# The triangular inverse of a gated DeltaNet chunk in 32-column blocks on four 32x32 array tiles

## What was changed

The inverse is now made only up to 32x32 blocks with 32-column matrices. `blocks`, `t` and `x` hold, for each head, 32 columns a partition: the four diagonal 32x32 blocks (two of each direction) stand on four groups of 32 partitions. A product is 32 matmuls of 32x32, on the four diagonal 32x32 tiles of the array, instead of 16 of 64x64. There are 4 joins in place of 5, each with all three products. The last doubling is written apart: `side` and `across`, 16 matmuls each on two tiles off the diagonal, two negating copies of 32 partitions on ScalarE between them, four copies of 32 partitions on ScalarE that spread `blocks` into the 64-column `u`, and two copies on VectorE that put the off-diagonal block there. The masks shrink to 32 columns; the first masked product on VectorE goes in four parts of 32 partitions. The rest of the delta rule keeps its 64x64 matmuls.

```diff
-        levels.append(np.where(half[:, None] == 0, f, g))
-        if 1 <= s < LEVELS - 1:
-            levelst.append(np.where(half[:, None] == 0, g, f))
-    out["levels"] = np.stack(levels, 1).reshape(P, LEVELS * CH)
-    out["levelst"] = np.stack(levelst, 1).reshape(P, (LEVELS - 2) * CH)
+        if s < LEVELS - 1:
+            own = (i % CH // QR)[:, None] * QR + np.arange(QR)[None, :]
+            levels.append(np.take_along_axis(np.where(half[:, None] == 0, f, g), own, 1))
+            if s >= 1:
+                levelst.append(np.take_along_axis(np.where(half[:, None] == 0, g, f), own, 1))
+    out["levels"] = np.stack(levels, 1).reshape(P, (LEVELS - 1) * QR)
+    out["levelst"] = np.stack(levelst, 1).reshape(P, (LEVELS - 2) * QR)
+    out["own"] = np.concatenate([np.eye(QR)] * 4)
...
-JOINS = LEVELS - 1
+QUADS = tuple(slice(q * QR, (q + 1) * QR) for q in range(4))
+JOINS = LEVELS - 2
 START = 1
 
 
 
-INV = 1 + 2 * JOINS
+
+INV = 1 + 2 * JOINS + 2
...
+            self.blocks, self.t, self.x = (buf(at, NH, QR) for at in (D_BLOCKS, D_T, D_X))
...
+    ORDER = ((0, 1), (3, 2))
+
+    def half_of(q):
+        return slice(q % 2 * QR, (q % 2 + 1) * QR)
...
+            def per_block(bank, left, right):
+
+                for h in range(NH):
+                    for q, rows in enumerate(QUADS):
+                        mm = pe.matmul(bank[rows, h * QR:(h + 1) * QR], left(rows, h, q), right(rows, h, q),
+                                       start=True, stop=True, tile_position=(q * QR, q * QR))
+                return mm
+
+            def block(buf):
+                return lambda rows, h, q: buf[rows, h, :]
+
+            def block_unit(rows, h, q):
+                return ident[rows, q * QR:(q + 1) * QR]
+
             def invert(st, it, n):
                 s, b = st.s, st.banks
                 if n == 0:
-                    pe.wait_ge(s["u0"], it * 2 + 2)
-                    per_direction(b[2], st.u, unit).then_inc(s["t0"], 1)
+                    pe.wait_ge(s["u0"], it * 5 + 5)
+                    per_block(b[2], block(st.blocks), block_unit).then_inc(s["t0"], 1)
+                    return
+                if n > 2 * JOINS:
+                    across(st, it, n)
                     return
                 j = (n - 1) // 2
                 if n % 2:
                     if j == 0:
                         pe.wait_ge(s["t0out"], it + 1)
                     else:
-                        pe.wait_ge(s["tjoin"], it * (JOINS - 1) + j)
-                    per_direction(b[0], st.ma[:, :, 1, :], of(st.t)).then_inc(s["x"], 1)
+                        pe.wait_ge(s["tjoin"], it * JOINS + j)
+                    per_block(b[0], lambda rows, h, q: st.ma[rows, h, 1, half_of(q)],
+                              block(st.t)).then_inc(s["x"], 1)
                     return
-                pe.wait_ge(s["xout"], it * JOINS + j + 1)
+                pe.wait_ge(s["xout"], it * (JOINS + 1) + j + 1)
                 if j == 0:
                     pe.wait_ge(s["qg"], it + 1)
                 else:
                     pe.wait_ge(s["ujoin"], it * JOINS + j)
-                if j < JOINS - 1:
-                    per_direction(b[2], st.u, of(st.x)).then_inc(s["tt"], 1)
-                per_direction(b[1], st.x, of(st.u)).then_inc(s["uu"], 1)
+                per_block(b[2], block(st.blocks), block(st.x)).then_inc(s["tt"], 1)
+                per_block(b[1], block(st.x), block(st.blocks)).then_inc(s["uu"], 1)
+
+            def across(st, it, n):
+
+                s, b = st.s, st.banks
+                if n == INV - 2:
+                    pe.wait_ge(s["tjoin"], it * JOINS + JOINS)
+                else:
+                    pe.wait_ge(s["xout"], it * (JOINS + 1) + JOINS + 1)
+                    pe.wait_ge(s["ujoin"], it * JOINS + JOINS)
+                for h in range(NH):
+                    for early, late in ORDER:
+                        c = slice(h * QR, (h + 1) * QR)
+                        if n == INV - 2:
+                            rows = QUADS[early]
+                            mm = pe.matmul(b[0][QUADS[late], c], st.ma[rows, h, 1, half_of(late)], st.t[rows, h, :],
+                                           start=True, stop=True, tile_position=(early * QR, late * QR))
+                        else:
+                            rows = QUADS[late]
+                            mm = pe.matmul(b[2][QUADS[early], c], st.x[rows, h, :], st.blocks[rows, h, :],
+                                           start=True, stop=True, tile_position=(late * QR, early * QR))
+                mm.then_inc(s["side" if n == INV - 2 else "across"], 1)
 
             def weights(st, it):
-                pe.wait_ge(st.s["ujoin"], it * JOINS + JOINS)
+                pe.wait_ge(st.s["acrossout"], it * 2 + 2)
+                pe.wait_ge(st.s["whole"], it * 4 + 4)
                 pe.wait_ge(st.s["kg"], it * 2 + 2)
...
             def invert(st, it, n):
                 if n == 0:
                     act.wait_ge(st.s["t0"], it + 1)
-                    act.activation(flat(st.t), st.banks[2][:, :], ACT.Copy).then_inc(st.s["t0out"], 1)
+                    act.activation(flat(st.t), st.banks[2][:, 0:NH * QR], ACT.Copy).then_inc(st.s["t0out"], 1)
+                elif n == INV - 2:
+                    act.wait_ge(st.s["side"], it + 1)
+                    for _, late in ORDER:
+                        rows = QUADS[late]
+                        ins = act.activation(flat(st.x[rows]), st.banks[0][rows, 0:NH * QR], ACT.Copy, scale=-1.0)
+                    ins.then_inc(st.s["xout"], 1)
                 elif n % 2:
                     act.wait_ge(st.s["x"], it * JOINS + (n + 1) // 2)
-                    act.activation(flat(st.x), st.banks[0][:, :], ACT.Copy, scale=-1.0).then_inc(st.s["xout"], 1)
+                    act.activation(flat(st.x), st.banks[0][:, 0:NH * QR], ACT.Copy, scale=-1.0).then_inc(st.s["xout"], 1)
+                elif n == INV - 1:
+
+                    act.wait_ge(st.s["ujoin"], it * JOINS + JOINS)
+                    act.wait_ge(st.s["new"], it + START)
+                    for q, rows in enumerate(QUADS):
+                        act.activation(st.u[rows, :, half_of(q)], st.blocks[rows], ACT.Copy).then_inc(st.s["whole"], 1)
...
-                mask = levels[:, 0:CH].unsqueeze(1).to_broadcast([P, NH, CH])
-                dve.scalar_tensor_tensor(st.u, st.ma[:, :, 1, :], -1.0, mask, ALU.mult, ALU.mult).then_inc(s["u0"], 1)
-                dve.wait_ge(s["u0"], it * 2 + 1)
-                dve.tensor_tensor(st.u, st.u, fold.unsqueeze(1).to_broadcast([P, NH, CH]), ALU.add).then_inc(s["u0"], 1)
+                for q, rows in enumerate(QUADS):
+                    mask = levels[rows, 0:QR].unsqueeze(1).to_broadcast([QR, NH, QR])
+                    dve.scalar_tensor_tensor(st.blocks[rows], st.ma[rows, :, 1, half_of(q)], -1.0, mask, ALU.mult,
+                                             ALU.mult).then_inc(s["u0"], 1)
+                dve.wait_ge(s["u0"], it * 5 + 4)
+                dve.tensor_tensor(st.blocks, st.blocks, unit_own.unsqueeze(1).to_broadcast([P, NH, QR]),
+                                  ALU.add).then_inc(s["u0"], 1)
...
-                    return of[:, at * CH:(at + 1) * CH].bitcast(U32).unsqueeze(1).to_broadcast([P, NH, CH])
-
-                if j < JOINS - 1:
-                    dve.wait_ge(s["tt"], it * (JOINS - 1) + j + 1)
-                    dve.sem_inc(s_turn, 1)
-                    dve.copy_predicated(st.t, mask(levelst, j), by_head(st.banks[2])).then_inc(s["tjoin"], 1)
+                    return of[:, at * QR:(at + 1) * QR].bitcast(U32).unsqueeze(1).to_broadcast([P, NH, QR])
+
+                dve.wait_ge(s["tt"], it * JOINS + j + 1)
+                dve.sem_inc(s_turn, 1)
+                dve.copy_predicated(st.t, mask(levelst, j), by_block(st.banks[2])).then_inc(s["tjoin"], 1)
                 dve.wait_ge(s["uu"], it * JOINS + j + 1)
                 dve.sem_inc(s_turn, 1)
-                dve.copy_predicated(st.u, mask(levels, j + 1), by_head(st.banks[1])).then_inc(s["ujoin"], 1)
+                dve.copy_predicated(st.blocks, mask(levels, j + 1), by_block(st.banks[1])).then_inc(s["ujoin"], 1)
+
+            def last_join(n, it):
+                st = streams[n]
+                dve.wait_ge(st.s["across"], it + 1)
+                dve.wait_ge(st.s["uzero"], 1)
+                for early, late in ORDER:
+                    rows = QUADS[early]
+                    dve.tensor_copy(st.u[rows, :, half_of(late)], by_block(st.banks[2])[rows]).then_inc(st.s["acrossout"], 1)
...
+                last_join(0, it)
                 join(1, it, JOINS - 1)
+                last_join(1, it)
```

More of the change, by code:

```diff
@@ L49 @@
 LEVELS = 6
+QR = 32
 EPS = 1e-6
@@ L111 @@
 for _k, _w in (("ident", P), ("fold", CH), ("after", P), ("upto", P), ("uptoc", CH), ("halves", P),
-               ("levels", LEVELS * CH), ("levelst", (LEVELS - 2) * CH), ("window", 3 * WC), ("slots", T), ("experts", NE),
```

(23 more changed lines are left out.)

## The computation

```python
D_MODEL, SEQ, HEAD_DIM, DN_CHUNK, N_HEADS_DN = 1024, 512, 64, 64, 8

def gated_delta_rule_chunked(q, k, v, g, beta):
    B, H, S, dk = q.shape
    n = S // DN_CHUNK
    q = chunks(q * dk ** -0.5)
    k, v, g, beta = chunks(k), chunks(v), chunks(g), chunks(beta)
    g_cum = jnp.cumsum(g, axis=-1)
    ...
    k_beta = k * beta[..., None]
    m = jnp.where(strict, jnp.einsum("bhnid,bhnjd->bhnij", k_beta, k) * decay, 0.0)
    eye = jnp.eye(DN_CHUNK, dtype=q.dtype)
    t_inv = lax.linalg.triangular_solve(m + eye, jnp.broadcast_to(eye, m.shape), left_side=True,
                                        lower=True, unit_diagonal=True)
    u = jnp.einsum("bhnij,bhnje->bhnie", t_inv, v * beta[..., None])
    w = jnp.einsum("bhnij,bhnjd->bhnid", t_inv, k_beta * jnp.exp(g_cum)[..., None])
    attn = jnp.where(incl, jnp.einsum("bhnid,bhnjd->bhnij", q, k) * decay, 0.0)
    ...
    def step(state, xs):
        q_c, k_c, u_c, w_c, a_c, gl_c = xs
        v_new = u_c - jnp.einsum("bhcd,bhde->bhce", w_c, state)
        o_c = jnp.einsum("bhcd,bhde->bhce", q_c, state) + jnp.einsum("bhij,bhje->bhie", a_c, v_new)
        state = state * jnp.exp(gl_c)[..., None, None] + jnp.einsum("bhcd,bhce->bhde", k_c, v_new)
        return state, o_c
    ...

def token_mixer(h, ...):
    proj = h @ w_in                       # then convolution, heads, norms
    ...
    o_f = gated_delta_rule_chunked(qa, ka, va, g_f, beta_f)
    o_b = flip(gated_delta_rule_chunked(flip(qa), flip(ka), flip(va), flip(g_b), flip(beta_b)))
    ...
    o_na = neighbourhood_attention(...)
    return jnp.concatenate([o_dn, o_na.astype(h.dtype)], axis=-1) @ w_out

def reference(x, c, ...):
    ada = jax.nn.silu(c) @ w_ada[l] + b_ada[l]
    ...
    y = token_mixer(rmsnorm(x, ...) * (1.0 + sc1) + sh1, ...)
    x = x + gt1 * rmsnorm(y, g_post_mix[l])
    y = hierarchical_moe(rmsnorm(x, ...) * (1.0 + sc2) + sh2, ...)   # 32 experts of 3 x 2 MB of weights
    return x + gt2 * rmsnorm(y, g_post_ffn[l])
```

## The kernel as it stood

| what | value |
|---|---|
| median of 3 runs | 1170.67 us |
| the profiled execution | 1173.11 us |
| its span in the trace | 1171.1 us |
| TensorE matmuls busy (PE) | 951.3 us, 81% |
| VectorE busy | 442.3 us, 38% |
| ScalarE busy | 282.1 us, 24% |
| matmuls of the line in `per_direction` (L956), left operand in the upper half of memory | 2304 records, 76.9 us, 219 ns each |
| mean granted clock of TensorE | 0.906 |

### Its profile

The page is one execution under the profiler, slowest core; times in us unless marked ns, Lnnn a source line. Parts: engine busy times, 40 slices in busy tenths (PEclk is TensorE's granted clock), DMA queues, the critical chain, the costliest instruction groups (busy, mean ns, idle before and its releaser), DMA issues. The chain is left out here.

```text
span 1171.1 us, 32200 instructions
## 1 busy us (share of the span) xinstructions
PE 951.3 (81%) x13664; PEld 620.9 (53%) x13665; DVE 442.3 (38%) x841; ACT 282.1 (24%) x544; POOL 179.7 (15%) x149
## 2 busy tenths in 40 slices
PE   3799999958799999999966956999999966677640
PEld 0477776535598998964543522555555533333220
DVE  1679824887456465513553100111111110000005
ACT  2222121127522222221131201222222211111003
POOL 0434441250302040010001000000000000000014
PEclk8799999988899999989986978999999988878785
DMA  9745446100200000055056999997898999999945
GB/s 350 272 159 188 155 144 215 55 0 1 79 4 4 4 3 4 4 227 205 1 216 245 404 408 407 408 406 309 298 383 307 405 405 409 408 407 407 407 169 210
DMA packets 83645, 266.21 MB, mean 227 GB/s; under 512 B 9392, under 2 KB 9648, under 8 KB 83312
## 3 DMA queue, kind: packets, MB, share of 16 engines
q1 hardware_dynamic: 75792, 254.74, 56.2%
q0 software_dynamic: 7776, 10.30, 2.7%
HBM read 256.83 MB, written 8.13 MB: 226 GB/s over the span
## 5 line engine op out<-in xcount | busy, mean ns | idle before, releaser
L1861 PE MATMUL bank<-upper 128*32 128x256 f32 x1984 | 136.1, 435 | 60.0 <-DMA upper<-in_w_up 56.3
L379 PE MATMUL bank<-parts 128*128 128x512 f32 x672 | 160.8, 398 | 7.7 <-ACT upper L474 7.7
L379 PEld LDWEIGHTS bank<-parts 128*128 128x128 f32 x672 | 126.9, 190 | 40.9 <-ACT upper L474 7.9
L1861 PEld LDWEIGHTS bank<-upper 128*32 128x32 f32 x1984 | 71.5, 125 | 122.8 <-issue 85.6
L1910 POOL DMA_DIRECT2D rows<-upper x46 | 32.0, 695 | 482.8 <-DVE upper L1966 280.3
L1844 PE MATMUL bank<-upper 128*32 128x256 f32 x1504 | 101.1, 388 | 4.6 <-DVE upper L1950 4.6
L1861 PE MATMUL bank<-lower,upper 128*32 128x256 f32 x960 | 68.3, 448 | 34.2 <-DMA lower<-in_w_up 29.5
L353 POOL TENSOR_TENSOR parts<-upper,parts 128x1024 fp32r<-128x1024 f32 x28 | 70.5, 2521 | 150.5 <-DVE parts L544 150.5
L1926 ACT ACTIVATE upper<-bank 128x128 f32<-128x128 f32 x46 | 12.7, 277 | 325.6 <-PE bank L1861 325.6
L1960 DVE TENSOR_TENSOR upper<-upper,bank 128x128 f32<-128x128 f32 x46 | 13.2, 287 | 196.5 <-ACT upper L1926 196.5
L956 PE MATMUL bank<-upper 64*64 64x64 f32 x2304 | 76.9, 219 | 3.5 <-ACT upper L1133 2.8
(11 more groups left out here) (296 smaller groups left out, 1134.0 us busy)
## 6 DMA issues: line engine op xcount, KB each, us to landing
lower<-in_w_down SPq DMA_DIRECT2D x22, 2048.0 KB, 24.5
upper<-in_w_up SPq DMA_DIRECT2D x21, 2048.0 KB, 23.8
upper<-in_w_gate SPq DMA_DIRECT2D x21, 2048.0 KB, 23.0
upper<-in_w_ada SPq DMA_DIRECT2D x12, 2048.0 KB, 12.4
lower<-in_w_gate SPq DMA_DIRECT2D x11, 2048.0 KB, 23.1
lower<-in_w_up SPq DMA_DIRECT2D x11, 2048.0 KB, 24.3
upper<-in_w_down SPq DMA_DIRECT2D x10, 2048.0 KB, 24.1
upper<-in_w_in SPq DMA_DIRECT2D x7, 2048.0 KB, 11.9
```

The source lines that it names most:

```text
L379: mm = pe.matmul(out, left, right[:, c, :], start=(c == 0 and i == 0), stop=(c == KC - 1 and i == 2))
L1861: mm = pe.matmul(psGU[strip, 0:2 * HQ], xT[:, c % (XQ // P), c // (XQ // P), :], gate_up[j][:, :, c, q * HQ:(q + 1) * HQ], start=(c == 0), ...
```

## Measured

The edit cost 7.1% of the run time.

The changed kernel took 1254.88 us (median of 4 runs, 1250.53 to 1259.66) against 1171.43 us before, a ratio of 1.071, 95% interval 1.0677 to 1.0744: 83 us slower. The forecast was 1143 us. Every profile shows one execution, and that of the 64x64 kernel with split matmuls (the first experiment) shows its slow one, 1339.65 us, where its other four took 1298.82 to 1305.95 us.

What follows compares the result with a forecast made beforehand. Prediction: TensorE bounds the delta rule; shorter inverse products save 41 us, 12 to 14 us come back for waits, copies and tile-size changes, net 28 us: 1143 us, range 1130 to 1184.

Steps and rivals of the forecast that it cites:

- That TensorE bounds the delta rule: Delta rule: TensorE matmuls busy 48.69 of 50 us at full clock, so shorter products shorten the stage.
- The size of a product on four tiles: Inverse's products as 32x32 matmuls on four tiles: 0.6 us each, 9 ns a record, against 0.93 us before.
- the saving of 5.2 us a chunk, 41 us: Chunk's inverse: 14.0 us for 15 products before, 8.8 us after; 5.2 us less for each of 8 chunks, 41 us.
- The 12 to 14 us that were to be given back: Delta rule: 3 us on each of 4 iterations for less-covered copy waits, last doubling's copies and changes between tile sizes.
- the 28 us of the forecast: Whole kernel: net gain of 28 us, the 41 us saving less the 12 to 14 us given back.
- The way to the other side: TensorE's records or instructions no faster than 16 ns: 64-record product 1.03 us, chunk's inverse 14.5, kernel about 1185 us; slower 0.28.

Runs made afterwards that it cites:

- the first experiment: The kernel before, with each of the inverse's 64x64 matmuls issued as two of 32 columns with the same weights: 1303.04 us against 1170.85, ratio 1.1122.

## Afterwards

### Why the prediction was wrong

The main cause: the change halves the array's time for a product by making it of twice as many instructions, and TensorE's instructions came no faster than one page of 256 about every 3.5 us. The delta rule went from 46 pages to 71, and from 192.5 to 277.3 us. With the same 32x32 tiles, copies and waits but half the inverse's matmuls (each for two heads, the odd heads' inverses left out) it had 44 pages and took 188.7 us; with each matmul cut in two it had 123 pages and took 469.0 us; with twice the columns in the same instructions it still had 71 and took 276.2 us. In the changed kernel TensorE stood idle for 71.3 us ahead of its new matmuls with no engine to wait for, in 46 gaps.

- **That TensorE bounds the delta rule was right as far as it went.** In the kernel before it was busy for 48.69 us of the 50 from 350 us on. What that did not say by itself is that a second limit lay close behind: the same 50 us have 1539 matmul records and 1536 weight loads, 3075 instructions, 12.0 pages, one every 4.2 us, and the closest two pages in that trace were 3.41 us apart. There was about a sixth of room, and the change asks for 6656 instructions more in the stage (208 matmuls a chunk, 4 instructions each, 8 chunks), 26 pages (25 more were counted in the window). At 3.5 us each 26 are 91 us; the stage grew by 84.8.
- **The size of a product on four tiles was right.** 0.6 us was forecast for 32 matmuls of 32x32, and their 64 records start in 0.64 us at the full clock when they are there, 10 ns each. It is also without effect: with twice the columns 177 records took 2.73 us in place of about 1.8, and the kernel took 1254.03 us, as the changed kernel does without that edit.
- **The step that failed is the saving of 5.2 us a chunk, 41 us.** It took a chunk's inverse from 14.0 us to 8.8 us, 13 products at 0.6 us and two at 0.5. It priced a product at its burst speed, 9 ns a record, over a stage that runs at it without a pause, and had no term for the delivery of twice as many instructions. Bursts go at 10 ns a record, but 128 records take about 3.5 us to be delivered, 27 ns a record, and a run of pages averages more. The 12 to 14 us that were to be given back for shorter cover and the last doubling are not what was lost: with those in place and half the matmuls the stage took 188.7 us. But that is only 3.8 us less than before the change, with fewer pages than it had, so even there the 28 us of the forecast were not to be seen; 18.1 us of gaps for instructions were left in it.
- **The way to the other side named the right suspect with a wrong size.** It had instructions not arriving faster than 16 ns a record, the rate at which the stage's output matmuls start (64 records in 1.02 us), and 1185 us. But 64 records in about 1 us are half a page, read from what had been delivered already; a rate of delivery is read over several pages. With 27 ns a record a product of 64 costs 1.75 us. So the range ended at 1184 us, just short of even this rival's 1185, where the time was 1254.88.
- **The clock.** The stage's mean granted clock fell from 0.99 to 0.67, a mix of its two levels, 1.2 and 2.4 GHz. It looks like the cause and is not: with twice the columns in the same instructions, and nearly the same pauses (61.0 us in place of 71.3), it was 0.92 and the time the same. While every page of the new matmuls is waited for, a slower array only fills the wait.

The Trainium skill has the unit: "Advanced Engine Details and Errata", section ISA Cache, gives a line of 16KB, 256 instructions, and only two lines; the packets of 16384 bytes and the gaps after each 128 records with their loads agree. "Runtime: NRT & Kernel Launch", section Instruction fetch mechanics, calls the cost of crossing such a block mostly hidden. Here it was not: the gap was 1.4 to 1.7 us in 3.5, and the measurement decides.

Why pages are 3.5 us apart shows in part. In the changed kernel the next page's packet starts 1.14 us after TensorE has resumed (median of 46 gaps), takes 1.04 us, and TensorE resumes 1.36 us after its end: 3.54 us, a round trip for one page at a time. With each matmul cut in two the same two medians are 1.14 and 1.38 us. So a page that TensorE uses up in 1.3 or 1.9 us is waited for, and one that lasts 3.9 us is not. What stays open is what the 1.14 and the 1.36 us consist of.

Open in part is also the kernel before with each of its inverse's 64x64 matmuls split into two of 32 columns: it took 1303.04 us, 132 more than unsplit. Its 76 pages at the 3.93 us that it needed for one at the full clock would be 299 us, 106 more than 192.5. In the one execution with a profile, of 1339.65 us, 50 us of the stage ran at the lower clock at 53 ns a record in place of 31; how much of the other 26 us that is, no trace shows.

### What to carry to other kernels

Before splitting TensorE work into smaller matmuls, count instructions: records and weight loads in a window, divided by 256, against the window's length. If a page is already used up in little more than 3.5 us, as here at 4.2, further tiles can gain little unless the matmuls become fewer too, for example wider ones that share weights. "issue" idle time at equal counts of records, with a small steady traffic in the instruction queue and everything else quiet, is the sign of it.

### What the hardware showed that was not expected

- TensorE's pages of 256 instructions came in a closed loop: resume, 1.14 us later the next page's packet, 1.04 us of packet, 1.36 us later resume again.
- On two diagonal 64x64 tiles an f32 matmul of 32 columns, with its weight load, took as long as one of 64, about 30 ns a record at full clock and 53 ns at half. On four diagonal 32x32 tiles a record of 32 columns took 10 ns at full clock and one of 64 columns 15.4 ns.
- At half clock, 128 records of 16 columns on 32x32 tiles took 1.90 us, 14.8 ns each.
- The clock of the stage had a mean of 0.67 with TensorE busy for 191.59 of 277.3 us, and of 0.92 with 200.38 of 276.2 us busy and twice the columns.
- On VectorE a copy of 32x256 took 0.42 us, as long as an addition of 128x256, and four operations of 32 partitions took 1.76 us where one of 128x512 had taken 0.69.
